# Encoder block on one core: z_b by rows as a third group per chunk, positions ahead of channels in the Fourier step, first norm folded into w_in, another hand-over to the experts

## The chip, the cores and the metric

The kernel runs on one core of one Trainium2 chip. The time is device time of one launch in microseconds (us). Three runs of the kernel before gave 1307.29, 1308.79 and 1309.45 us; the median is 1308.79 us. Engines are named as the profile names them: PE is TensorE's matrix multiply and PEld its weight load, DVE is VectorE, ACT is ScalarE, POOL is GpSimd, SP is SyncE, which issues most of the DMAs.

## The reference

One layer on 1024 tokens of width 1024, in float32. Cut to what matters here:

```python
xn  = rms_norm(x, norm1_g)                # x / sqrt(mean(x*x) + eps) * g
z   = xn @ w_in                           # (1024, 1536)
u, v = split(gelu(z[:, :1024]))           # 512 + 512 columns
v   = layer_norm(v, ln_g, ln_b)
A   = u * (w_s[h] @ v[chunk, :, h] + b_s) # per chunk of 128 tokens and head h of 64 columns
B   = real(fft2(z[:, 1024:].reshape(1024, 8, 64), axes=(positions, channels), norm='ortho'))
h   = x + concat(rms_norm(A, ga), rms_norm(B, gb)) @ w_out
hn  = rms_norm(h, norm2_g)
out = rms_norm(h + experts(hn) + shared_expert(hn), final_norm_g)
```

The experts are 64 gated MLPs (1024 to 256 to 1024), 8 per token; one shared MLP of the same size sees all tokens.

## The kernel before

Every engine has its own program, written out in order; semaphores join them. A chunk is 128 tokens (8 chunks). Precise products with large matrices are made of three single-rate products: an operand is split on ACT into a rounded part (`..._high`, type fp32r) and on DVE into what is left (`..._rest`), and PE adds high·high, high·rest and rest·high into one PSUM bank. Where no split is made, PE multiplies plain float32.

**First projection.** For each chunk DVE multiplies x by its inverse root mean square and by `g1_row` (`norm_x`, L1298); PE turns the result by eight transposes (`turn_x`, L505); ACT and DVE copy the two halves to `T`; ACT and DVE split that into `xt_high` and `xt_rest`. `z_a` (L522) makes 48 products for the u and v halves, 24 for each bank, and ACT writes them out through Gelu. For the first chunk the products go k by k as the split pieces of `w_in` become ready (`high_w_in` on ACT, `rest_w_in` on DVE). When all eight chunks are done, `z_b` (L558) multiplies the last 512 columns of `w_in` by `T` in plain float32, eight groups of eight instructions, in a layout with channels on the partitions. Four groups stand before and four behind the gating products.

**Gating.** `L578` multiplies `w_s` by v for each of eight heads; DVE multiplies by u (L1349); ACT squares the eight chunks, POOL makes the inverse roots, DVE scales (L1354), PE turns the chunks (L588) and ACT copies them to `T` (L1011).

**Fourier step.** DVE combines the four quarters of the positions (L1375 to L1388, the "butterfly", results in `U`). For five residues s0, PE multiplies by the channel table (`chan`, L606), ACT and DVE copy the bank to `V`, and PE multiplies by the position table (`posn`, L618). The result is squared (ACT), scaled to `yb` (POOL and DVE, two rows of chunks for s0 = 1 to 3), turned (`turn_b`), and copied to `T` (L1042). Between these, ACT and DVE split `w_out` piece by piece (L1023, L1427). Then `w_o` (L655) multiplies by `w_out`.

**Shared expert, hand-over, experts.** The shared expert's eight parts run while the router's tables are made. `shared_down(c)` is written out by ACT (`shared_out(c)`) into one of two buffers `ob[:, 0]` and `ob[:, 1]`, which SP stores; a buffer is written again when its store has landed. Then come 93 items of up to 128 gathered rows: turn the rows (`turn_item`), 24 products with gate and up weights (`gate_up`, L846), 12 with the down weights (`down`, L860), two transposes (`turn_h`, L868). The weights are loaded, split on ACT and DVE, and kept two experts deep. POOL gathers rows, copies the item's gate (`keep_gate`) and adds results with indirect DMAs. The order of the first items in PE's program is: `shared_down(6)`, `turn_item(0)`, `shared_down(7)`, `gate_up(0)`, `turn_item(1)`, `turn_h(0)`, `gate_up(1)`, `turn_item(2)`, `down(0)`, `turn_h(1)`, `gate_up(2)`.

Of the kernel before, what the change touches and what calls it, by code (L numbers as in the profile page):

```python
# [67 lines left out]
def build(nc, x, g1, w_in, ln_g, ln_b, wsT, bsT, ga, gb, w_out, g2, w_router, rbias, wg, wu, wd,  # L68
          sg, su, sd, dft_pos, dft_ch, gf, out, hn_d, y_d):
    ctx = ExitStack()  # L70
    with ctx:
# [29 lines left out]
        w_in_sb = place("w_in_sb", [P, KD, 3 * DA], F32, W_AT)  # L101

        w_in_high = place("w_in_high", [P, KD, 2 * DA], F32R, X_AT)
        w_in_rest = place("w_in_rest", [P, KD, 3 * DA], F32R, W_AT)
# [9 lines left out]
        U = place("U", [P, 8, 4, P], F32, W_AT + 32 * KB)  # L114
# [10 lines left out]
        ab = place("ab", [P, 2, 4, 512], F32, V_AT)  # L125
        yb = place("yb", [P, NC, DA], F32, V_AT)
        zT = place("zT", [P, 4, S], F32, Z_AT)
        rows = place("rows", [P, 2, D], F32, S_AT)
        dt = place("dt", [P, 2, 4, P], F32, R_AT)
        V = place("V", [P, 2, 4, 2, P], F32, S_AT)  # L130
        dpos = place("dpos", [P, 2, HALF + 1, P], F32, D_AT)
        swap = place("swap", [P, P], F32, D_AT + 5 * KB)
        sd_w = place("sd_w", [P, KF, D], F32, D_AT)
        sd_rest = place("sd_rest", [P, KF, D], F32R, D_AT)
        g1_row = place("g1_row", [P, D], F32, R_AT)
# [29 lines left out]
        dch = place("dch", [P, 3, 2, P], F32)  # L165
        C_AT = top[0] - 3 * KB
# [71 lines left out]
        def sem(name):  # L238
# [10 lines left out]
        s_sq, s_r1, s_xs, s_t1, s_t1a, s_t1d = (sem(n) for n in (  # L249
            "sq1", "rstd1", "xn_rows", "xn_tr", "xn_evac_act", "xn_evac_dve"))  # L250
        s_za, s_ge, s_ln, s_vp, s_zb, s_ze = (sem(n) for n in (
            "za_done", "gelu_done", "ln_step", "v_ready", "zb_done", "zT_ready"))
# [102 lines left out]
        def _(sp):  # L355
            sp.dma_start(x_ring[:, 0, :], x_v[0]).then_inc(s_x[0], 16)
            sp.dma_start(g1_row[:, :], spread(g1, D)).then_inc(s_g1, 16)
            w_in_v = w_in.rearrange("(p k) e -> p k e", k=KD)
            for k in range(KD):
                if k == 1:  # L360
                    sp.dma_start(x_ring[:, 1, :], x_v[1]).then_inc(s_x[1], 16)
                sp.dma_start(w_in_sb[:, k, 0:2 * DA], w_in_v[:, k, 0:2 * DA]).then_inc(s_wi[k], 16)

            def next_x(c):
                sp.wait_ge(s_xs, c - 1)
                sp.dma_start(x_ring[:, c % 2, :], x_v[c]).then_inc(s_x[c], 16)

            next_x(2)
            sp.dma_start(lng_row[:, :], spread(ln_g, DA)).then_inc(s_small, 16)
# [7 lines left out]
            next_x(4)  # L377
            sp.dma_start(w_in_sb[:, :, 2 * DA:], w_in_v[:, :, 2 * DA:]).then_inc(s_wib, 16)
            for c in range(5, NC):
                next_x(c)  # L380
# [4 lines left out]
            sp.wait_ge(s_za, 2 * NC)  # L385
            for c in range(NC):
                sp.dma_start(xh[:, c, :], x_v[c]).then_inc(s_x[c], 16)
            sp.dma_start(dpos[:, :, :, :], dft_pos).then_inc(s_dft, 16)
            sp.dma_start(dch[:, :, :, :], dft_ch).then_inc(s_dft, 16)

            sp.wait_ge(s_zb, 8)
# [109 lines left out]
        def _(pe):  # L501
# [7 lines left out]
            def turn_x(c):  # L509
                pe.wait_ge(s_xs, c + 1)  # L510
                if c >= 2:

                    pe.wait_ge(s_t1a, c - 1)
                    pe.wait_ge(s_t1d, c - 1)
                turn_rows(rows[:, c % 2, :], (0, 1) if c % 2 == 0 else (6, 7)).then_inc(s_t1, 1)

            def z_a_products(c, half, k):

                cols_ = slice(half * DA, (half + 1) * DA)
                high, rest = w_in_high[:, k, cols_], w_in_rest[:, k, cols_]  # L520
                for n, (x_, w_) in enumerate(((xt_high, high), (xt_high, rest), (xt_rest, high))):
                    mm = pe.matmul(ps[2 + 2 * (c % 2) + half][:, :], x_[:, c % 2, k, :], w_,  # L522
                                   start=(k == 0 and n == 0), stop=(k == KD - 1 and n == 2))
                return mm

            def z_a(c):

                pe.wait_ge(s_xth, c + 1)
                pe.wait_ge(s_xtl, c + 1)
                if c == 0:  # L530

                    for k in range(KD):
                        if k == 4:
                            turn_x(1)
                        pe.wait_ge(s_wih, k + 1)
                        pe.wait_ge(s_wil, k + 1)
                        for half in range(2):
                            mm = z_a_products(c, half, k)
                            if k == KD - 1:
                                mm.then_inc(s_za, 1)  # L540
                    return
                for half in range(2):
                    if c >= 2:
                        pe.wait_ge(s_ge, 2 * (c - 2) + half + 1)
                    for k in range(KD):
                        mm = z_a_products(c, half, k)
                    mm.then_inc(s_za, 1)

            def z_b(g):
                th, et = g // 4, g % 4  # L550
                if g == 0:
                    pe.wait_ge(s_wib, 32)
                if g < 4:
                    pe.wait_ge(s_ge, 2 * (NC - 2) + g + 1)
                else:
                    pe.wait_ge(s_ze, g - 3)
                for k in range(KD):
                    mm = pe.matmul(ps[2 + g % 4][:, :], w_in_sb[:, k, 2 * DA + et * P:2 * DA + (et + 1) * P],  # L558
                                   T[:, k, th * 512:(th + 1) * 512], start=(k == 0), stop=(k == KD - 1))
                mm.then_inc(s_zb, 1)  # L560
# [19 lines left out]
            for g in range(4, 8):  # L580
                z_b(g)
            pe.wait_ge(s_ya, NH)
            for c in range(NC):
                pe.wait_ge(s_yn, c + 1)
                if c >= 4:
                    pe.wait_ge(s_tae, c - 3)
                for k in range(4):
                    tr = pe.transpose(ps[free4[c % 4]][:, k * P:(k + 1) * P], u_sb[:, c, k * P:(k + 1) * P], ident[:, :])  # L588
                tr.then_inc(s_ta, 1)


            terms = {0: [(0, 0)], 4: [(1, 0)], 1: [(2, 0), (3, 2)], 2: [(4, 0), (5, 2)], 3: [(6, 0), (7, 1)]}

            def chan(s0):
                if s0 < 2:

                    pe.wait_ge(s_ze, 8)
# [5 lines left out]
                for pair in range(4):  # L603
                    bank = ps[2 + 2 * (s0 % 2) + pair // 2]
                    for n, (a, m) in enumerate(terms[s0]):
                        mm = pe.matmul(bank[:, (pair % 2) * 256:(pair % 2 + 1) * 256], U[:, a, pair, :],  # L606
                                       dch[:, m, :, :], start=(n == 0), stop=(n == len(terms[s0]) - 1))
                mm.then_inc(s_v, 1)

            def posn(s0):  # L610
                pe.wait_ge(s_va, s0 + 1)
                pe.wait_ge(s_vd, s0 + 1)
                if s0 < 2:
                    pe.wait_ge(s_tae, NC)
                else:
                    pe.wait_ge(s_yb, ROWS_AFTER[s0 - 2])
                for ri in range(2):
                    mm = pe.matmul(ps[s0 % 2][:, :], dpos[:, ri, s0, :], V[:, s0 % 2, :, ri, :],  # L618
                                   start=(ri == 0), stop=(ri == 1))
                mm.then_inc(s_y, 1)  # L620

            def turn_b(n):
# [5 lines left out]
                if n >= 2:  # L628
                    pe.wait_ge(s_tbe, n - 1)
# [30 lines left out]
            for s0 in range(HALF + 3):  # L660
                if s0 <= HALF:
                    chan(s0)
                if 1 <= s0 <= HALF + 1:
                    posn(s0 - 1)
# [165 lines left out]
            shared_down(6)  # L830
# [44 lines left out]
            def item(i, u, turn, now, before, last_one=False):  # L875
# [3 lines left out]
                if isinstance(i, int) and i == 1:  # L879
                    pe.wait_ge(s_y0, NC)  # L880
                if before:
# [29 lines left out]
            shared_down(NC - 1)  # L911
# [30 lines left out]
        def _(act):  # L942
# [12 lines left out]
            def evac_x(c):  # L955
                act.wait_ge(s_t1, c + 1)
                act.activation(T[:, 0:4, c * P:(c + 1) * P], ps[0 if c % 2 == 0 else 6][:, :].rearrange(
                    "p (k t) -> p k t", k=4), ACT.Copy).then_inc(s_t1a, 1)

            def gelu(c):  # L960
                for half, dst in enumerate((u_sb, v_sb)):
                    act.wait_ge(s_za, 2 * c + half + 1)
                    act.activation(dst[:, c, :], ps[2 + 2 * (c % 2) + half][:, :], ACT.Gelu).then_inc(s_ge, 1)

            def split_x(c):
                act.wait_ge(s_t1a, c + 1)
                act.wait_ge(s_t1d, c + 1)
                if c >= 2:
                    act.wait_ge(s_za, 2 * (c - 1))
                act.activation(xt_high[:, c % 2, :, :], T[:, :, c * P:(c + 1) * P], ACT.Copy).then_inc(s_xth, 1)  # L970

            def high_w_in(k):
                act.wait_ge(s_wi[k], 16)
                act.activation(w_in_high[:, k, :], w_in_sb[:, k, 0:2 * DA], ACT.Copy).then_inc(s_wih, 1)

            sq1(0)
            high_w_in(0)
            for c in range(NC):
                evac_x(c)
                split_x(c)  # L980
                if c == 0:
                    high_w_in(1)
                    high_w_in(2)
                    sq1(1)
                    for k in range(3, KD):
                        high_w_in(k)
                if c + 2 < NC:
                    sq1(c + 2)
                if c >= 1:
                    gelu(c - 1)  # L990
            gelu(NC - 1)


            def evac_z(g):
                act.wait_ge(s_zb, g + 1)
# [1036 lines left out]
```

## Time and profile before

| | us |
|---|---|
| median of three runs | 1308.79 |
| the profiled execution | 1309.23 |
| its span, first to last instruction | 1307.5 |
| PE busy in the span | 1274.9 |
| ACT, DVE, POOL busy | 772.1, 869.0, 458.5 |

The profiled execution's own time is 1.73 us longer than its span. The page's slices show a granted TensorE clock of nine tenths or more in all but one of 40 slices, and a DMA share of nine tenths or more from the middle of the span on. The chain of waits is followed back from the last instruction, so a stage in which PE stands on it from end to end is bound by PE, and the pieces between are the waits.

### The profile page before, as it was taken

How to read it: one execution, taken by the hardware profiler on the slowest of the kernel's cores; microseconds unless marked ns; L12 is line 12 of the kernel's file. 1: busy time of each engine (PE TensorE's matmuls, PEld its weight loads, DVE VectorE, ACT ScalarE, POOL GpSimd, SP SyncE). 2: the span in 40 equal slices, each digit the busy share in tenths (PEclk: the TensorE clock that was granted, in tenths of full speed). 3: DMA queues.
4: the chain of work that ended last, by engine and by line, in shares of the span. 5: the costliest groups of instructions: out<-in, count | busy, mean ns of one | idle time of the engine just before them, and what ended most of it. 6: DMA issues, size and time to landing. Idle time of an engine off the chain costs nothing.

```text
span 1307.5 us, 26949 instructions
## 1 busy us (share of the span) xinstructions
PE 1274.9 (98%) x6095; PEld 1036.4 (79%) x6096; DVE 869.0 (66%) x1228; ACT 772.1 (59%) x1083; POOL 458.5 (35%) x600
## 2 busy tenths in 40 slices
PE   6999999999998999999999999999999999999996
PEld 5885467888786888888888888888888888888885
DVE  5430464458864777677777677767767777677767
ACT  5321244224355777677776777767667777677763
POOL 2432301000021444444444444443434444444463
PEclk9999999999998999999999999999999999999999
DMA  9304032221356999999999999999999999999989
GB/s 336 107 1 161 0 129 97 97 97 65 123 205 243 285 344 330 330 322 320 334 329 297 329 326 347 323 330 338 334 333 316 325 341 326 314 326 318 350 243 257
DMA packets 81268, 337.65 MB, mean 258 GB/s; under 512 B 12624, under 2 KB 15696, under 8 KB 64592
## 3 DMA queue, kind: packets, MB, share of 16 engines
q1 hardware_dynamic: 53872, 251.19, 49.7%
q0 software_dynamic: 27360, 86.01, 27.1%
q8 instruction: 19, 0.31, 0.1%
q14 instruction: 17, 0.14, 0.0%
HBM read 288.59 MB, written 65.27 MB: 271 GB/s over the span
## 4 chain that ended last, share of the span: by engine, by line
PE 95%; DVE 2%; DMA 1%; ACT 1%; issue 0%; POOL 0%; POOLq 0%; SPq 0%; ACTq 0%; DVEq 0%
PE ps L846 39%; PE ps_out L860 20%; PE ps L505 7%; PE ps L522 7%; PE ps L655 6%; PE ps L558 4%; PE ps L706 3%; PE ps L868 2%; PE ps L900 1%; PE ps_out L688 1%; PE ps L606 1%; DMA y_rows_dram<-ob 1%; PE ps_out L734 1%; DMA g_row<-in_norm_g 0%; PE ps_out L900 0%; PE ps L734 0%
## 5 line engine op out<-in xcount | busy, mean ns | idle before, releaser
L846 PE MATMUL ps<-w_gu,xTh 128*128 x1488 | 470.7, 398 | 6.5 <-DVE xTl L1685 6.5
L1484 DVE TENSOR_TENSOR w_gu<-raw_gu,w_gu (+1 forms) x256 | 296.6, 1220 | 67.8 <-ACT w_gu L1153 67.5
L846 PEld LDWEIGHTS ps<-w_gu,xTh 128*128 128x128 f32 x1488 | 275.2, 189 | 60.4 <-issue 7.1
L846 PE MATMUL ps<-w_gu,xTl 128*128 x744 | 292.7, 393 | 0.0
L1153 ACT ACTIVATE w_gu<-raw_gu (+1 forms) x256 | 249.9, 1050 | 0.5 <-issue 0.5
L860 PE MATMUL ps_out<-w_dn,hTh 128*128 x744 | 242.3, 407 | 0.0
L1897 POOL DMA_INDIRECT y_rows_dram<-ob,idxs x90 | 146.2, 1624 | 147.2 <-ACT ob L1176 141.0
L1491 DVE TENSOR_TENSOR w_dn<-raw_dn,w_dn (+1 forms) x128 | 151.6, 1225 | 24.1 <-ACT w_dn L1157 20.4
L846 PEld LDWEIGHTS ps<-w_gu,xTl 128*128 128x128 f32 x744 | 140.6, 189 | 29.3
L860 PEld LDWEIGHTS ps_out<-w_dn,hTh 128*128 128x128 f32 x744 | 133.2, 189 | 25.3 <-issue 0.2
L860 PE MATMUL ps_out<-w_dn,hTl 128*128 x372 | 145.9, 392 | 0.0
L1881 POOL COPY gate<-Xg 128x1 f32 x92 | 47.9, 521 | 268.4 <-PE ps L505 174.9
L1685 DVE TENSOR_TENSOR xTl<-ps,xTh 128x512 fp32r<-128x512 f32 x186 | 119.4, 683 | 29.2 <-ACT xTh L1168 29.2
L1157 ACT ACTIVATE w_dn<-raw_dn (+1 forms) x128 | 128.6, 1055 | 3.9 <-issue 1.0
L1168 ACT ACTIVATE xTh<-ps 128x512 fp32r<-128x512 f32 x186 | 101.1, 595 | 46.0 <-PE ps L505 46.0
L1163 ACT ACTIVATE hs<-ps 128x256 f32<-128x256 f32 x93 | 35.7, 384 | 150.9 <-PE ps L846 150.9
L1870 POOL DMA_INDIRECT Xg<-hn_rows_dram,idxg x91 | 97.9, 1076 | 74.2 <-POOL idxg L1867 71.0
L1678 DVE SCALAR_TENSOR_TENSOR hh<-hs,gate,ps 128x256 f32<-128x256 f32 x93 | 44.3, 476 | 109.9 <-ACT hs L1163 109.9
L505 PEld LDWEIGHTS ps<-ident,Xg 128*128 128x128 f32 x736 | 96.0, 190 | 7.6
L505 PE MATMUL ps<-ident,Xg 128*128 128x128 f32 x736 | 96.4, 274 | 0.0
L1176 ACT ACTIVATE ob<-ps_out 128x1024 f32<-128x1024 f32 x92 | 93.9, 1021 | 0.0
L1812 POOL TENSOR_SCALAR rs<-ms 128x1 f32<-128x1 f32 x37 | 18.4, 497 | 208.0 <-ACT junk L945 206.9
(291 smaller groups left out, 1666.8 us busy)
## 6 DMA issues: line engine op xcount, KB each, us to landing
raw_gu<-in_w_gate SPq DMA_DIRECT2D x64, 1024.0 KB, 7.2
raw_gu<-in_w_up SPq DMA_DIRECT2D x64, 1024.0 KB, 11.0
raw_dn<-in_w_down SPq DMA_DIRECT2D x64, 1024.0 KB, 12.8
x_ring<-in_x SPq DMA_DIRECT2D x8, 512.0 KB, 5.1
w_in_sb<-in_w_in SPq DMA_DIRECT2D x8, 512.0 KB, 10.0
xh<-in_x SPq DMA_DIRECT2D x8, 512.0 KB, 7.4
w_out_sb<-in_w_out SPq DMA_DIRECT2D x1, 4096.0 KB, 12.9
hn_rows_dram<-rows SPq DMA_DIRECT2D x8, 512.0 KB, 2.6
```

Source lines behind the costliest of these rows:

```text
L505: last = pe.transpose(ps[banks[k // 4]][:, (k % 4) * P:(k % 4 + 1) * P], src[:, k:D:KD], ident[:, :])
L846: mm = pe.matmul(ps[3][:, :], x_[:, k, :], w_gu[:, bass.ds(at, 1), part, :, k, :], start=(k == 0 and part == 0 and x_ is xTh), stop=(k == ...
L860: mm = pe.matmul(ps[6 + half][:, :], h_[:, k, :], w_dn[:, bass.ds(at, 1), part, k, half * 512:(half + 1) * 512], start=(k == 0 and part == ...
L1153: act.activation(gu_part(w_gu[:, :, 0, :, :, :], at, m), gu_part(raw_gu, at, m), ACT.Copy).then_inc(s_hg, 1)
L1157: act.activation(w_dn[:, bass.ds(at, 1), 0, k, :], raw_dn[:, bass.ds(at, 1), k, :], ACT.Copy).then_inc(s_hd, 1)
L1168: act.activation(xTh[:, half * 4:half * 4 + 4, :], ps[1 + half][:, :].rearrange("p (k t) -> p k t", k=4), ACT.Copy).then_inc(s_xa, 1)
L1176: act.activation(ob[:, u, :], ps_out[:, :], ACT.Copy).then_inc(s_oa, 1)
L1484: dv.tensor_tensor(gu_part(w_gu[:, :, 1, :, :, :], at, m), gu_part(raw_gu, at, m), gu_part(w_gu[:, :, 0, :, :, :], at, m).bitcast(F32), AL ...
L1491: dv.tensor_tensor(w_dn[:, bass.ds(at, 1), 1, k, :], raw_dn[:, bass.ds(at, 1), k, :], w_dn[:, bass.ds(at, 1), 0, k, :].bitcast(F32), ALU.s ...
L1685: dv.tensor_tensor(xTl[:, part, :], ps[1 + half][:, :].rearrange("p (k t) -> p k t", k=4), xTh[:, part, :].bitcast(F32), ALU.subtract).the ...
L1870: gp.indirect_dma_start(out=Xg_first[:, :] if isinstance(i, int) and i == 0 else Xg[:, u, :], out_offset=None, in_=hn_d[:, :], in_offset=b ...
L1897: gp.indirect_dma_start(out=y_d[:, :], out_offset=bass.IndirectOffsetOnAxis(ap=idxs[:, u:u + 1], axis=0), in_=ob[:, u, :], in_offset=None, ...
```

## The change

- x is turned as it comes from memory. The inverse root is applied later, as the `scale` of the ACT instruction that writes a bank of z out. `g1` (as a column per contraction row, `g1_col`) is multiplied into `w_in` where that is split. `norm_x` and the copies to `T` are gone; the turned x is split straight from PSUM in two halves.
- z_b becomes a third group of 24 split products per chunk, with tokens on the partitions (`Z_GROUPS`: v, u, z_b). Its 512 columns of `w_in` are loaded early and split as well (`high_w_b`, `rest_w_b`). ACT writes the first four chunks out; for the last four DVE forms sum and difference with the first four straight from PSUM (`far_half`).
- The Fourier step multiplies by the position table first (`posn`, `U` as the weights, 256 columns) and by the channel table second (`chan`, `V` as the weights, 40 instructions of 128 columns in place of 10 of 512).
- The gating's normalisation and turning is interleaved with the first steps of the Fourier step. `w_out` and the second copy of x are loaded from the end of the z groups on. The split of `w_out` begins one step later (s0 = 2).
- Hand-over: ACT's `evac_xT(0)` stands ahead of `shared_out(6)`, and `shared_down(7)` and `shared_out(7)` move behind `turn_item(1)` and `evac_xT(1)`.

```diff
             def turn_x(c):
-                pe.wait_ge(s_xs, c + 1)
+                pe.wait_ge(s_x[c], 16)
...
+            def z(c, part):
+                pe.wait_ge(s_xth, 2 * c + 2)
+                pe.wait_ge(s_xtl, 2 * c + 2)
+                n = GROUP_NO[c, part]
+                if n >= 4:
+                    earlier = Z_GROUPS[n - 4]
...
+                for k in range(KD):
+                    mm = z_products(c, part, k)
+                mm.then_inc(s_za, 1)
...
-            for c in range(NC):
-                if 1 <= c < NC - 1:
+            first_z()
+            for c, part in Z_GROUPS[2:]:
+                if part == 1 and c + 1 < NC:
                     turn_x(c + 1)
-                z_a(c)
-            for g in range(4):
-                z_b(g)
+                z(c, part)
...
-            for g in range(4, 8):
-                z_b(g)
...
+                    mm = pe.matmul(bank[:, ...], U[:, a, pair * P:(pair + 1) * P],
+                                   dpos[:, s0, m:m + 2, :], ...)
...
+                for pair in range(4):
+                    for ri in range(2):
+                        mm = pe.matmul(ps[s0 % 2][:, pair * P:(pair + 1) * P], V[:, s0 % 2, pair, ri, :], dch[:, ri, :], ...)
...
+            def evac(c, part):
+                act.wait_ge(s_za, GROUP_NO[c, part] + 1)
+                act.wait_ge(s_r1, c + 1)
+                to, how = ((u_sb, ACT.Gelu), (v_sb, ACT.Gelu), (zb, ACT.Copy))[part]
+                act.activation(to[:, c, :], ps[2 + GROUP_NO[c, part] % 4][:, :], how, scale=rs[:, 0, c:c + 1]).then_inc(s_ge, 1)
...
-                if 1 <= s0 <= KD // 2:
-                    high_w_out(2 * s0 - 2)
-                    high_w_out(2 * s0 - 1)
+                if 2 <= s0 <= KD // 2 + 1:
+                    high_w_out(2 * s0 - 4)
+                    high_w_out(2 * s0 - 3)
...
+                fly(dv.scalar_tensor_tensor(out=a[:, c - HALF, :], in0=far, scalar=rs[:, 0, c:c + 1], in1=near, op0=ALU.mult, op1=ALU.add))
+                fly(dv.scalar_tensor_tensor(out=near, in0=far, scalar=rs[:, 0, c:c + 1], in1=near, op0=ALU.mult, op1=ALU.subtract))
...
             sp.dma_start(x_ring[:, 0, :], x_v[0]).then_inc(s_x[0], 16)
-            sp.dma_start(g1_row[:, :], spread(g1, D)).then_inc(s_g1, 16)
+            sp.dma_start(g1_col[:, :], g1.rearrange("(p k) -> p k", k=KD)).then_inc(s_g1, 16)
...
+            sp.wait_ge(s_za, len(Z_GROUPS))
+            sp.dma_start(dpos[:, :, :, :], dft_pos).then_inc(s_dft, 16)
             for c in range(NC):
                 sp.dma_start(xh[:, c, :], x_v[c]).then_inc(s_x[c], 16)
-            sp.wait_ge(s_zb, 8)
             sp.dma_start(w_out_sb[:, :, :], w_out.rearrange("(k p) d -> p k d", p=P)).then_inc(s_wo_in, 16)
...
             shared_out(5)
+            act.wait_ge(s_tab, 1)
+            evac_xT(0)
             shared_out(6)
-            act.wait_ge(s_tab, 1)
-            second = expert(1)
-            evac_xT(0)
-            shared_out(NC - 1)
...
+Z_GROUPS = [(0, 0), (0, 1), (1, 1), (1, 0), (0, 2), (1, 2)] + [(c, part) for c in range(2, 8) for part in (1, 0, 2)]
```

Three places in the engines' programs follow. In brackets stand the semaphores that an instruction waits for.

DVE of the kernel before, between the last layer norm and the first copy of `V`: gating (L1349), gating's scaling (L1354), then the butterfly (L1375 on; three more such quarters are left out).

```order
L1349 SCALAR_TENSOR_TENSOR u_sb<-ps,bsp,u_sb 128x8x64 [waits sgu_done,small_in]
...
L1354 SCALAR_TENSOR_TENSOR u_sb<-u_sb,rs,ga_row 128x512 [waits rstda] x8
L1375 TENSOR_TENSOR ab<-zT 128x512 [waits zT_ready]
L1376 TENSOR_TENSOR ab<-zT 128x512
...
L1384 TENSOR_TENSOR U<-ab 128x1024 [waits butterfly]
...
L1411 COPY V<-ps 128x512 [waits V_done,butterfly]
```

The same place of the changed kernel.

```order
L1359 SCALAR_TENSOR_TENSOR za_far<-ps,rs,zb 128x512 [waits rstd1,z_group_done]
L1361 SCALAR_TENSOR_TENSOR zb<-ps,rs,zb 128x512 [waits butterfly]
...
L1385 TENSOR_TENSOR dt<-zb 128x512 [waits butterfly]
...
L1387 TENSOR_TENSOR U<-za_far 128x1024
...
L1390 TENSOR_TENSOR U<-za_far 128x1024 [waits butterfly]
...
L1400 SCALAR_TENSOR_TENSOR u_sb<-ps,bsp,u_sb 128x8x64 [waits z_evac_act,sgu_done,small_in,butterfly]
...
L1412 COPY V<-ps 128x512 [waits V_done]
L1405 SCALAR_TENSOR_TENSOR u_sb<-u_sb,rs,ga_row 128x512 [waits rstda] x2
...
L1405 SCALAR_TENSOR_TENSOR u_sb<-u_sb,rs,ga_row 128x512 [waits rstda] x6
```

The whole butterfly has moved ahead of the gating on DVE, and the gating's scaling now stands around the first copies of `V`.

PE of the kernel before, from the gating products to the Fourier step (L578 gating, L558 z_b, L588 turning of the gating, L606 channel table).

```order
L578 MATMUL ps<-v_sb,wsp 128x512 [waits small_in,v_ready]
...
L578 MATMUL ps_out<-v_sb,wsp 128x512 [waits ya_ready] x2
L558 MATMUL ps<-T,w_in_sb 128x512 [waits zT_ready]
...
L588 MATMUL ps<-ident,u_sb 128x128 [waits ya_normed,ya_ready]
...
L606 MATMUL ps<-dch,U 128x256 [waits butterfly,w_in_uv_then_other_in1,zT_ready]
```

The same place of the changed kernel (L573 gating, L602 position table, L615 channel table, L583 turning of the gating).

```order
L524 MATMUL ps<-w_b_high,xt_rest 128x512
...
L573 MATMUL ps<-v_sb,wsp 128x512 [waits small_in,v_ready]
...
L573 MATMUL ps_out<-v_sb,wsp 128x512 [waits ya_ready] x2
L602 MATMUL ps<-dpos,U 128x256 [waits w_in_uv_then_other_in1,butterfly,z_far_half_combined,z_evac_act]
...
L615 MATMUL ps<-dch,V 128x128 [waits ya_ready,V_evac_dve,V_evac_act]
...
L583 MATMUL ps_out<-ident,u_sb 128x128 [waits ya_ready,ya_normed]
```

No z_b product stands any more between the gating products and the Fourier step.

ACT of the kernel before, at the hand-over (L1138 and L1140 `shared_out`, L1168 `evac_xT`, L1157 split of the first down weights).

```order
L1138 ACTIVATE ob<-ps_out 128x1024 [waits shared_stored0,shared_down]
...
L345 TENSOR_LOAD tab [waits tables_ready]
...
L1168 ACTIVATE xTh<-ps 128x512 [waits x_tr]
...
L1140 ACTIVATE ob<-ps 128x512 [waits shared_stored1,shared_down]
...
L1157 ACTIVATE w_dn<-raw_dn 128x1024 [waits gate_kept,down_landed]
```

The same place of the changed kernel (L1189 `evac_xT`, L1159 and L1161 `shared_out`, L1178 the split, L1184 the first item's Silu).

```order
L1189 ACTIVATE xTh<-ps 128x512 [waits x_tr,tables_ready]
...
L1159 ACTIVATE ob<-ps_out 128x1024 [waits shared_stored0,shared_down]
L1178 ACTIVATE w_dn<-raw_dn 128x1024 [waits gate_kept,down_landed]
...
L1184 ACTIVATE hs<-ps 128x256 [waits gate_up]
L1189 ACTIVATE xTh<-ps 128x512 [waits x_tr]
...
L1161 ACTIVATE ob<-ps 128x512 [waits shared_stored1,shared_down]
```

The copy of the first item's turned rows has moved ahead of the instruction that waits for a store, and the split of the first down weights still stands behind it.

## Rows read from the trace of the kernel before

**Rows 1.** The page's chain that ended last: shares by engine.
```profile
PE 95%; DVE 2%; DMA 1%; ACT 1%; issue 0%; POOL 0%; POOLq 0%; SPq 0%; ACTq 0%; DVEq 0%
```

**Rows 2.** Chain in order of time, first projection: start us, length us, what.
```profile
1.28 5.61 DMA g_row<-in_norm_g
...
8.43 1.96 PE ps L505 x8
...
13.62 8.03 PE ps L522 x24
...
63.44 0.88 PE ps_out L505 x8
64.32 10.93 PE ps L522 x48
```

**Rows 3.** Timeline of ACT, first 40 us: start, length, engine, line, tiles, [idle before].
```profile
4.30 1.06 ACT L945 ACTIVATE junk<-x_ring 128x1024 bf16<-128x1024 f32 x1 [2.18 <-DMA x_ring<-in_x]
...
8.71 1.06 ACT L974 ACTIVATE w_in_high<-w_in_sb 128x1024 fp32r<-128x1024 f32 x1 [3.27 <-DMA w_in_sb<-in_w_in]
```

**Rows 4.** Chain in order of time, from the first z_b group to `w_o`.
```profile
109.73 27.47 PE ps L558 x64
137.20 1.72 PE ps L578 x4
...
144.06 27.48 PE ps L558 x64
...
183.50 3.45 PE ps L606 x16
...
205.69 5.70 PE ps L655 x24
```

**Rows 5.** Timeline of DVE, 143 to 180 us: gating and butterfly.
```profile
143.24 1.61 DVE L1349 SCALAR_TENSOR_TENSOR u_sb<-ps_out,bsp,u_sb 128x512 f32<-128x512 f32 x2
146.66 0.75 DVE L1354 SCALAR_TENSOR_TENSOR u_sb<-u_sb,rs,ga_row 128x512 f32<-128x512 f32 x1 [1.80 <-POOL rs L1814]
148.17 0.75 DVE L1354 SCALAR_TENSOR_TENSOR u_sb<-u_sb,rs,ga_row 128x512 f32<-128x512 f32 x1 [0.76 <-POOL rs L1814]
...
174.12 1.23 DVE L1384 TENSOR_TENSOR U<-ab 128x1024 f32<-128x1024 f32 x1
...
179.42 1.29 DVE L1380 SCALAR_TENSOR_TENSOR U<-dt,ab 128x512 f32<-128x512 f32 x2
```

**Rows 6.** ACT's groups by line and shape, 0 to 330 us: busy, mean ns, idle before.
```profile
L1042 ACT ACTIVATE T<-ps_out 128x512 f32<-128x512 f32 x8 | 8.4, 1136 | 4.6 <-PE ps_out L633 4.6
...
L1023 ACT ACTIVATE w_out_high<-w_out_sb 128x1024 fp32r<-128x1024 f32 x8 | 8.0, 1057 | 0.3 <-DMA w_out_sb<-in_w_out 0.3
...
L945 ACT ACTIVATE junk<-u_sb 128x512 bf16<-128x512 f32 x8 | 5.0, 630 | 7.3 <-DVE u_sb L1349 7.1
...
L1011 ACT ACTIVATE T<-ps 128x512 f32<-128x512 f32 x4 | 2.2, 626 | 0.0
```

**Rows 7.** DMA issues, 0 to 240 us: count, KB each, median us to landing.
```profile
w_out_sb<-in_w_out SPq DMA_DIRECT2D x1, 4096.0 KB, 12.9
w_in_sb<-in_w_in SPq DMA_DIRECT2D x1, 2048.0 KB, 11.6
```

**Rows 8.** Chain in order of time, hand-over.
```profile
383.19 9.71 DMA y_rows_dram<-ob
...
396.20 7.92 PE ps L846 x24
...
407.26 7.36 PE ps L846 x24
```

**Rows 9.** Waits of all engines, 370 to 480 us: total, times, longest us.
```profile
PE ps L846 <- DVE xTl L1685: 6.5, 2, 4.8
```

**Rows 10.** Timeline at the hand-over, PE and ACT.
```profile
387.63 1.04 PE L505 MATMUL ps<-ident,Xg_first 128*128 128x128 f32 x8
...
395.81 2.03 ACT L1157 ACTIVATE w_dn<-raw_dn 128x1024 fp32r<-128x1024 f32 x2
```

More of the change, by code:

```diff
@@ L953, in sq1, with split_x @@
                 square(x_ring[:, c % 2, :], D ** -0.5, 0, c, s_sq)
-            def evac_x(c):
+            def split_x(c):
                 act.wait_ge(s_t1, c + 1)
[L957 to L963, printed above, removed]
@@ L976, in _ @@
[L976 to L995, printed above, removed]
-                act.activation(zT[:, g % 4, (g // 4) * 512:(g // 4 + 1) * 512], ps[2 + g % 4][:, :],
-                               ACT.Copy).then_inc(s_ze, 1)
@@ new lines, in _ @@
+            split_x(0)
+            for k in range(KD):
+                high_w_in(k)
+                if k == 2:
+                    sq1(0)
+            split_x(1)
+            sq1(1)
+            for m in range(4):
+                high_w_b(m)
+            for c, part in Z_GROUPS[0:4]:
+                evac(c, part)
+            evac(0, 2)
+            split_x(2)
+            sq1(2)
+            evac(1, 2)
+            for c in range(2, NC):
+                if c + 1 < NC:
+                    split_x(c + 1)
+                    sq1(c + 1)
+                for part in (1, 0, 2):
+                    if (c, part) in ON_ACT:
+                        evac(c, part)
@@ L1205, in item @@
                 evac_h(i)
-                if not (isinstance(i, int) and i == 0):
+                if isinstance(i, int) and i == 0:
+                    second = expert(1)
+                    with act.If(second[0] > 0):
+                        act.wait_ge(s_rg, second[1] + 1)
+                        split_gu(second[2], range(GU_PARTS))
+                else:
                     evac_out(i - 1, (u - 1) % TURN, turn if u else turn - 1)
@@ new lines, in _, with fly, far_half @@
+            steps = [0]
+            def fly(*instructions):
+                for ins in instructions:
+                    steps[0] += 1
+                    ins.then_inc(s_bf, 1)
+                dv.wait_ge(s_bf, steps[0])
+            a, b = za_far, zb
+            dif, tot = dt[:, 0, :], dt[:, 1, :]
+            def far_half(c):
+                dv.wait_ge(s_za, GROUP_NO[c, 2] + 1)
+                dv.wait_ge(s_r1, c + 1)
+                near, far = zb[:, c - HALF, :], ps[2 + GROUP_NO[c, 2] % 4][:, :]
+                fly(dv.scalar_tensor_tensor(out=a[:, c - HALF, :], in0=far, scalar=rs[:, 0, c:c + 1], in1=near,
+                                            op0=ALU.mult, op1=ALU.add))
+                fly(dv.scalar_tensor_tensor(out=near, in0=far, scalar=rs[:, 0, c:c + 1], in1=near,
+                                            op0=ALU.mult, op1=ALU.subtract))
+                dv.sem_inc(s_ze, 1)
@@ new lines, in turned @@
+            def turned(j, r):
+                fly(*(dv.scalar_tensor_tensor(out=U[:, j + im, :], in0=part, scalar=r, in1=b[:, 2 * im, :],
+                                              op0=ALU.mult, op1=ALU.add)
+                      for im, part in ((0, dif), (1, tot))))
+            rest_x(0)
+            for k in range(KD):
+                rest_w_in(k)
+            rest_x(1)
+            for m in range(4):
+                rest_w_b(m)
+            norm_v(0)
+            rest_x(2)
+            norm_v(1)
@@ new lines, in _ @@
+            for c in range(2, NC):
+                if c + 1 < NC:
+                    rest_x(c + 1)
+                norm_v(c)
+                if c >= HALF:
+                    far_half(c)
+            fly(dv.tensor_tensor(dif, b[:, 1, :], b[:, 3, :], ALU.subtract),
+                dv.tensor_tensor(tot, b[:, 1, :], b[:, 3, :], ALU.add),
+                dv.tensor_tensor(U[:, 6:8, :], a[:, 0:2, :], a[:, 2:4, :], ALU.add))
+            fly(dv.tensor_tensor(U[:, 0, :], U[:, 6, :], U[:, 7, :], ALU.add))
```

361 lines of the change are left out of this document (171 added, 190 removed).

## The prediction

> **What bounds the kernel now.** I read the page's chain first: PE carries 95% of it [rows 1], so a microsecond less of PE work or of PE standing still is a microsecond less of time, and work on other engines counts only where PE waits for it. Then I read the chain in order of time in three places. At the start PE does nothing useful until 13.62 us: the g1 row lands at 6.89, DVE normalises, eight turns take 1.96, and the copies and splits follow [rows 2]. From there to 171.54 it is PE without a gap: 48 products of a chunk in 10.93, so 24 in 5.46, and z_b in two stretches of 27.5 for 64 rows [rows 2, 4]. From 171.54 to the first product with w_out at 205.69, 34.15 us, PE shares the chain with DVE and ACT [rows 4]. At the hand-over a store of 9.71 us holds ACT, and PE waits 6.5 us in two pieces [rows 8, 9]. The reader is to see that the change touches all four places, and no others.
>
> **Front.** x has landed by 4.30 [rows 3]. PE can turn it at once: 1.96 brings us to 6.3 [rows 2]. Two half copies on ACT at 0.63 [rows 6] end at 7.5. The first piece of w_in landed at 8.71 behind x and the g1 row [rows 2, 3]; the row's 512 KB are gone and 4 KB take their place, so I expect the piece about when the row came, at 6.9. Then ACT's pass of 1.06 ends at 8.6 [rows 3], and a DVE pass over 1024 columns, 1.23 [rows 5], at 9.8. The first product comes at 9.8 in place of 13.62: 3.8 us won. If the piece still lands at 8.71 the sum is 11.0 and the gain 2.6; those are my bounds, up to 4.3 if copies overlap a little. The seven pieces behind it follow at a DVE pass each, 1.25, while PE needs 1.37 for a piece's six products, so PE stays the slower one.
>
> **z_b.** Before: 54.95 in two stretches [rows 4]. After: eight groups of 24 products at 5.46 [rows 2], 43.7. That is 11.2 us less. Each chunk now costs ACT two half copies, a square and two or three bank copies (some 4.5 us) and DVE two half subtractions, a layer norm and, for four chunks, two passes from PSUM (some 4.5), beside 17.3 us of PE (0.88 of turns and three groups). PE has four banks in turn, so a copy may come 16 us late; I cost these at nothing. The new load of 2 MB for z_b is issued when the first square is done, about 14 us. It took 11.6 before [rows 7], so it lands at 25.6; ACT's eight half passes and DVE's lag end it near 31.5. The first z_b group wants it at 36: PE has by then (from 9.8) 14.4 us as before for its first two groups, one set of turns and two groups. The cover is 4.5 us. The z groups then end at 149.6 (109.73 - 3.8 + 43.7).
>
> **Fourier stretch.** Count from 149.6. Before, this work took 34.15 plus the 6.87 of the gating products (four times 1.72, [rows 4]), which stood between the z_b groups: 41.0. Now step by step.
> - DVE goes first through the last `far_half` (two passes, 1.6), difference and sum (1.3) and the rest of the butterfly, which took 6.6 from L1384 to the end of the last L1380 pair [rows 5]: 9.5. Only then comes the gating's product on DVE, 0.8 [rows 5].
> - PE has four banks for eight gating products. It makes four by 3.4, then stands until 10.3. I see such a pause in the hand-over: after 4.8 us of waiting the next 24 products took 7.92 in place of 5.46, and after the shorter wait 7.36 [rows 8, 9]; which I read as the 1.2 GHz level at first and 2.4 GHz later. So I add 2.4: the eighth gating product ends at 16.1.
> - `posn(0)`, four instructions at 0.43 [rows 4], ends at 17.8; ACT copies it at 18.4. In ACT's program the eight squares of the gating stand behind that copy. At 0.63 and the read-out of the sum [rows 6] I take 0.75 each: 24.4. DVE's scaling follows at 1.51 per chunk [rows 5], to 31.5, and is not later than ACT.
> - From 24.4 ACT sets the pace: four copies to V at 0.6, four squares at 0.7, eight copies of the turned gating at 0.63, five strided copies to T at 1.14, six w_out passes at 1.06 and one part of the concatenation at 0.63 [rows 6]: 22.9. I add 2.5 where ACT needs a bank that PE is still filling, and 1.5 for DVE's last w_out pass and subtraction behind it: 51.3.
> So `w_o` starts at 51.3 where 41.0 was: 10.3 us lost. Bounds: with no half rate and no wait of ACT, 46. At the other end PE's work after 10.3 is 33.7 (3.4 gating; 32 instructions at 0.43; 40 at a quarter of 0.86, as many columns as the ten of 512 before; 60 turns at 0.11, swaps double), and if ACT's 12 us for T and w_out lay beside none of it: 58.4. I take 51.3, since those passes did lie beside PE before. w_out's load is covered: at the rate of its row (4 MB in 12.9, [rows 7]) position table, x and w_out, 9.4 MB, take at most 28.9, and the first w_out pass is due near 35. From `w_o` on PE works through as before.
>
> **Hand-over.** PE's work from the end of `shared_down(5)` is the same in both kernels, in another order. What stood there was 6.5 of waiting [rows 9] and the half-rate excess, 7.92 + 7.36 - 10.93 = 4.35 [rows 2, 8]: 10.8. Now PE turns item 0 at 384.9 on the old clock (387.63 less one `shared_down` of 2.7, [rows 10]), ACT copies it before the instruction that waits, and `gate_up(0)` starts when `shared_down(6)` ends. It goes on to 397.6: 0.9 + 2.7 + 5.5 + 0.9 + 2.7. ACT, meanwhile, is let go by the store at 392.9 [rows 8], writes a part out (1.0), splits the down weights (2.0, [rows 10]) and only then makes item 0's Silu, 396.3. DVE's down-weight passes end near 397.4, gate product and subtraction of item 1 at 399.2. So PE waits 2.0 in all before `gate_up(1)` and `gate_up(2)`. 10.8 - 2.0 = 8.8 won. Bounds: 5, if the rows of item 0 land only at 387.6 or if POOL, which copies item 1's gate after the last shared store has landed (9.7 after an issue at 398.8), makes `gate_up(2)` wait 1.7 longer; 10.5 at best. Weights loaded from then on have slack: PE waits for no load in these 110 us [rows 9].
>
> **Sum.** 3.8 + 11.2 - 10.3 + 8.8 = 13.5 less. The profiled execution took 1309.23, 0.4 above the median of the runs, so 1295.7; I say 1296.
>
> **Rivals.**
> - *The Fourier stretch is a chain of hand-offs* (15%). ACT, DVE and POOL pass each bank on, and nothing lies beside PE: 58.4, so 1303. For it: in the changed order turns of the gating, squares and copies share ACT with V. Against: from the second such step at 183.50 to `w_o` it took 22.2 before, six w_out passes included [rows 4].
> - *PE stays at half rate through that stretch, and the change is slower* (6%). Place: between the fifth gating product and `w_o`. If every wait on ACT lets the clock fall again, 33.7 of work takes 67.4, the stretch 77.7 and the whole 1322. It decides from 67.4 us for the stretch on (41.0 + 23.8 won elsewhere + 2.6). Against it: before, PE waited there too, and eight instructions still took 3.45 [rows 4], the full rate. The Trainium skill (TensorE: Matmul & The Clock Gate, "HAM oscillation") speaks for it: pauses drop the clock to half, and work in bursts pays the restart each time. By that rule the trace agrees for the two pauses of the hand-over and not for the short waits of this stretch.
> - *The split z_b columns come late* (6%). If the 2 MB land only at 36 us, behind pieces of w_in, x and the small rows on the same queue, splits end near 42, PE stands 6 and loses 2.4 at half rate: 1304. Against: the queue moved 4 MB in 12.9 [rows 7].
> - *The hand-over gives only 5* (10%): 1299.5.
> - *Better than I say*, Fourier at 46 and 10.5 at the hand-over (6%): 1289.
>
> **How the numbers follow.** The forecast itself has 57%, with 1291 to 1300. A difference of 0.2%, 2.6 us, is about what a measurement of this kernel can tell from none. The chain of hand-offs and the late columns lie just inside "faster", and a few us on top of them make "same"; the slow Fourier stretch is "slower", with a little for what I have not seen. Faster 0.85, same 0.08, slower 0.07. The range 1288 to 1305 leaves out the half-rate case and the ends of two others.
>
> **What the profile will show.** First product near 10 us; z groups that end near 150 without a PE gap; DVE's butterfly ahead of the gating, PE standing some 7 us there; `w_o` near 201, 5 earlier than before; no wait of 4 us before `gate_up(0)`, `gate_up(2)` 14 earlier than 418.5. I am wrong if PE waits inside the z groups, if w_out's landing ends a wait, or if the stretch from the last z group to `w_o` is far from 51.

## The result, and the profile after

The changed kernel took 1297.09 us in the median of four executions, beside 1309.12 for the kernel before, also in the median of four: a ratio of 0.9912 (95% interval 0.9892 to 0.9932), or 12.0 us less; 1296.0 was predicted. The four are 1295.87, 1296.66, 1297.51 and the profiled one, 1299.9, the longest. A later second set of five, beside nine runs of the kernel before (again 1309.12), gave 1296.69, a ratio of 0.9912 (0.9899 to 0.9926), and a profile of an execution of 1296.47. The two profiles differ in one place, so both are shown. Starts in us, as the chain of waits has them:

| point of the program | before | predicted | changed, 1299.9 us | changed, 1296.5 us |
|---|---|---|---|---|
| first product | 13.62 | 9.8 | 10.36 | 10.65 |
| end of the z groups | - | 149.6 | 149.92 | 149.82 |
| first product of `w_o` | 205.69 | 201.0 | 201.58 | 201.05 |
| `gate_up(2)` | 418.52 | about 404.5 | 408.77 | 405.22 |
| end of the span | 1307.5 | - | 1298.2 | 1294.7 |

The chain of waits of the first profile, in order of time (start, length, what; x24 means that 24 instructions are merged), in four pieces: front and z groups, gating, Fourier stretch, hand-over.

```profile
1.75 5.97 DMA w_in_sb<-in_w_in
7.75 1.16 ACT w_in_high L980
8.93 1.30 DVE w_in_rest L1332
10.36 7.94 PE ps L524 x24
...
65.49 16.36 PE ps L524 x72
...
117.22 32.70 PE ps L524 x144
149.95 0.76 DVE za_far L1359
...
160.27 3.78 PE ps L573 x4
164.05 2.43 PE ps_out L573 x4
166.48 5.18 PE ps L602 x24
171.66 1.78 PE ps L615 x16
173.45 0.87 PE ps_out L583 x8
174.32 3.47 PE ps L602 x16
...
190.12 0.69 ACT junk L951 x2
...
198.48 2.36 DVE w_out_rest L1453 x2
200.84 0.61 DVE cat_rest L1431
...
201.58 5.69 PE ps L654 x24
...
379.18 12.07 DMA y_rows_dram<-ob
...
397.58 7.29 PE ps L850 x24
...
408.77 1.39 PE ps L850 x6
```

Against [rows 2, 4]: the front is one load, one ACT pass and one DVE pass, and the three z groups of a chunk cost 16.36 (at 65.49, and twice that at 117.22), with nothing but turns between them. The two stretches of 27.5 for z_b are gone. In their place DVE's combinations and butterfly stand alone in the chain from 149.95 to 160.27. From there PE carries the chain without a gap up to the second positions piece, 174.32 to 177.79. Behind it PE and ACT take turns in the chain, and from 190.12 to 201.45 ACT and DVE stand in it without PE. PE itself, behind its 6.9 us wait, waits only 3.6 us up to `w_o`. This is seen in PE's waits, from two windows of that profile, 149 to 202 and 370 to 480 us (engine, line, what it waited for: us, times, longest):

```profile
PE ps L573 <- DVE u_sb L1400: 6.9, 1, 6.9
PE ps L654 <- DVE cat_rest L1431: 1.5, 1, 1.5
PE ps_out L583 <- ACT T L1020: 0.9, 2, 0.5
PE ps_out L632 <- ACT T L1020: 0.8, 1, 0.8
PE ps L615 <- issue: 0.4, 1, 0.4
...
PE ps L872 <- DVE hh L1704: 2.2, 1, 2.2
PE ps L850 <- DVE xTl L1711: 1.0, 1, 1.0
```

The two waits of [rows 9], 4.8 and 1.7 us, are gone; 2.2 and 1.0 stand there now. The windows of the same profile give PE's busy time and the granted clock between these points (window, length, PE busy and its instructions, granted clock as a share of 2.4 GHz, DMA share, GB/s):

```profile
149.92:160.27 10.35, 3.43 (x8) 0.92 0.90 349
160.27:166.48 6.21, 6.21 (x9) 0.59 1.03 413
166.48:201.58 35.10, 31.47 (x217) 1.00 0.38 152
...
396.50:405.80 9.30, 8.29 (x34) 0.82 0.76 278
```

After the 6.9 us wait the second half of the gating products runs at 0.59, most of it at the 1.2 GHz level, and then the clock is back. The same happens once more at the hand-over in this execution. In the second profile it does not; its chain there:

```profile
384.19 5.60 PE ps L850 x24
...
390.67 2.77 PE ps L739 x12
393.46 0.60 ACT ob L1161
...
394.57 5.85 DMA y_rows_dram<-ob
...
401.96 1.14 DVE w_gu L1510
...
405.22 4.81 PE ps L850 x20
```

Here the copy of shared chunk 6, which waits for chunk 4's store, began at 388.54, 9.9 us after that store's issue at 378.65, and no longer holds the chain. In the first profile the store took 12.07, where before it took 9.71 [rows 8].

### The profile page after: what moved, and what is told of

Same layout as the page of the kernel before. It is cut to its first block, busy times and chain, and to the rows that moved or that the text cites. A ratio compares the mean times of both kernels' runs of the same rounds, so it can differ in the third digit from the quotient of the medians.

```text
span 1298.2 us, 27241 instructions
## 1 busy us (share of the span) xinstructions
PE 1264.8 (97%) x6219; PEld 1051.4 (81%) x6220; DVE 855.0 (66%) x1222; ACT 774.0 (60%) x1087; POOL 454.8 (35%) x600
## 4 chain that ended last, share of the span: by engine, by line
PE 94%; DVE 2%; ACT 1%; DMA 1%; issue 0%; POOL 0%; SPq 0%; POOLq 0%; ACTq 0%; DVEq 0%
PE ps L850 39%; PE ps_out L864 20%; PE ps L524 10%; PE ps L506 7%; PE ps L654 6%; PE ps L711 3%; PE ps L872 2%; PE ps L906 1%; PE ps_out L693 1%; PE ps L602 1%; DMA y_rows_dram<-ob 1%; PE ps_out L739 1%; DMA w_in_sb<-in_w_in 0%; PE ps_out L906 0%; PE ps L739 0%
## 5 line engine op out<-in xcount | busy, mean ns | idle before, releaser
L1178 ACT ACTIVATE w_dn<-raw_dn (+1 forms) x128 | 128.5, 1054 | 3.0 <-SPq L444 0.4
L1189 ACT ACTIVATE xTh<-ps 128x512 fp32r<-128x512 f32 x186 | 101.1, 596 | 45.2 <-PE ps L506 45.2
L1184 ACT ACTIVATE hs<-ps 128x256 f32<-128x256 f32 x93 | 35.8, 384 | 143.0 <-PE ps L850 143.0
L1838 POOL TENSOR_SCALAR rs<-ms 128x1 f32<-128x1 f32 x37 | 14.7, 396 | 211.2 <-ACT junk L951 210.3
```

Of the source, the lines that this page charges most:

```text
L1178: act.activation(w_dn[:, bass.ds(at, 1), 0, k, :], raw_dn[:, bass.ds(at, 1), k, :], ACT.Copy).then_inc(s_hd, 1)
L1189: act.activation(xTh[:, half * 4:half * 4 + 4, :], ps[1 + half][:, :].rearrange("p (k t) -> p k t", k=4), ACT.Copy).then_inc(s_xa, 1)
```

## The experiments

Ratios are against the kernel before, run on the same chip. For the hand-over one figure is used throughout: the time from the first product of `w_o` to `gate_up(2)`, which leaves out what was won ahead. It is 212.83 before, 207.19 and 204.17 in the two profiles of the changed kernel.

**The new hand-over alone.** The kernel before with that part of the diff only (PE's `shared_down(6)` and `(7)`, ACT's `evac_xT(0)`, `shared_out(6)`, `(7)` and the second expert's split). 

> The kernel before with only the new order of the hand-over between the shared expert and the first items (shared products of chunk 7 behind gate and up of item 0; on ScalarE the copies of chunks 6 and 7 behind item 0's rows; the second expert's split behind item 0). Theory, from the trace of the changed kernel: the new order wins 5.7 us there, since it takes away the 4.8 and 2 us waits for item 0's remainders and puts in a 2.2 us wait for item 0's gated rows (ScalarE stands 8 us for a store's landing) and half-rate products behind it. So about 1303.4 (1302 to 1305). Rival, the prediction's term: the order is worth 8.8 us by itself, and the 3 us that are missing come from what the other three parts did to the state that the stage starts in: about 1300.3.

Measured: 1300.95, ratio 0.9944 (0.9931 to 0.9958), 7.3 us less. The interval holds both figures (5.7 and 8.8); the trace decides for the rival's: from `w_o` to `gate_up(2)` it takes 203.91, 8.9 less than before. PE's timeline (the bracket is its wait and what ended it):

```profile
398.77 0.44 PE L867 MATMUL ps<-ident,hh 128*128 128x128 f32 x2 [0.35 <-DVE hh L1680]
400.22 0.73 PE L845 MATMUL ps<-w_gu,xTh 128*128 x2 [1.01 <-DVE xTl L1687]
```

The waits are 0.35 and 1.01 where the first profile of the changed kernel had 2.2 and 1.0, and the 24 products of `gate_up(1)` took 5.73, not 7.29.

**The old hand-over in the changed kernel.** The same lines the other way. 

> The changed kernel with the old order of the hand-over: the other three parts alone. Theory, parts that add up: the first projection 3.3, the z_b groups 11.2 and the Fourier stretch -10.7 leave 4 us of gain ahead of the shared stage, and the order of the hand-over is worth what it won in the trace of the changed kernel, 5.7: about 1303 (1302 to 1305). Rival: the order is worth the predicted 8.8 and something else behind it took 3 back, so that without it the time goes up by 8.8, about 1306.

Measured: 1305.88, ratio 0.9982 (0.9973 to 0.9991), 2.4 us less than before. Its waits are those of [rows 9] again:

```profile
392.93 1.22 PE L851 MATMUL ps<-w_gu,xTh 128*128 x2 [4.88 <-DVE xTl L1709]
404.23 0.73 PE L851 MATMUL ps<-w_gu,xTh 128*128 x2 [1.72 <-DVE xTl L1709]
```

`w_o` starts at 202.18, 3.5 earlier than before; the hand-over takes 213.3, 0.5 more; and the stretch behind it loses another 1.2 (from `gate_up(2)` to the end of the span 890.2, 889.0 before). The profiled execution, 1307.44, is the slowest of the eleven. The rival's 1306 held: without the new order the hand-over is 9.1 longer than in the second profile (213.3 - 204.2). What it left open, why the first profile showed 5.6, is the next run's question; why 1.2 was lost behind it stays open. The two halves, 7.3 and 2.4, add up to 9.7, and the whole is 12.0 to 12.4; the intervals overlap, so no interplay is shown.

**The changed kernel again.** No edit. 

> The changed kernel once more, beside the others on one chip. In its first profile chunk 4's store of the shared rows took 12.1 us to land and gate and up of item 1 began 3.6 us behind chunk 7's shared products and at half rate; in the kernel before with the new hand-over alone that store took 10.2 us and the products began 1.8 us behind, at full rate. Theory 1: the long landing belongs to that one execution, and the order of the hand-over is worth what it is worth alone: gate and up of item 2 near 405.5 instead of 408.8 (before 418.3), less the 4 us won ahead of it 8.8 to 9, and about 1296 in time. Theory 2: the earlier start of the stage makes the landing long each time: 12 us again, gate and up of item 2 near 408.8, about 1297.

Theory 2 is out, since the landing is not long each time: the store landed in 9.9 and `gate_up(2)` started at 405.22, as theory 1 has it. The time, 1296.69, lies between the two. How often the long landing comes, two profiles cannot tell. From `w_o` on the hand-over wins 8.7 (212.83 - 204.17), about as it does alone (8.9). One of these five executions took 1300.74 and the rest 1295.82 to 1297.41; whether the long landing is what made that one longer was not profiled.

**The store out of ACT's way.** In the program of ACT, with `shared_out(7)` already there:

```diff
             evac_xT(0)
-            shared_out(6)
             act.wait_ge(s_rd, 1)
             act.wait_ge(s_gt, 1)
             split_dn(1)
...
                 if isinstance(i, int) and i == 0:
+                    shared_out(NC - 2)
                     shared_out(NC - 1)
```

> The changed kernel with ScalarE's copy of shared chunk 6, which waits for the landing of chunk 4's store, put behind the split of the first down weights, item 0's Silu and item 1's rows. Theory: that landing (12.1 us here) is what holds item 0's gated rows and so gate and up of item 1: without it the transposes follow chunk 7's shared products at once, gate and up of item 1 starts 3.3 us earlier and at full rate (1.9 us more), about 1292 (1291 to 1294). Rival: the copies of chunks 6 and 7 then come too late for the down products of item 0, which wait for both in the same bank, and the wait only moves there: 1296 to 1298, as the changed kernel.

Measured: 1302.3, ratio 0.9951 (0.9938 to 0.9965). Half of the theory came true: `gate_up(1)` started at 393.36, with no gap behind chunk 7's shared products and at full rate. What was lost stands in the chain behind it:

```profile
394.82 7.47 DMA y_rows_dram<-ob
402.29 4.70 issue
406.99 0.40 DVE hh L1704
...
408.97 7.77 PE ps L850 x24
```

POOL copies the gate of item 1 only when the last shared store has landed (402.29), and in this profile not before 406.71; for the time between, the chain shows nothing that POOL waited for. What it did in these 4.4 us stays open. PE waited 4.7 us for the gated rows, and the 24 products of `gate_up(2)` took 7.77 instead of 5.48. The rival was right that the wait only moves, but it named the wrong place and thought it free: the changed kernel is 5 us faster.

**POOL's waits put later, alone and with the store.** POOL awaits the shared stores only ahead of its first addition of an item's rows:

```diff
-            gp.wait_ge(s_shst[0], 16 * 4)
-            gp.wait_ge(s_shst[1], 16 * 4)
             turn_of_items(0)
...
+                if isinstance(i, int) and i == 1:
+                    gp.wait_ge(s_shst[0], 16 * 4)
+                    gp.wait_ge(s_shst[1], 16 * 4)
                 if not (isinstance(i, int) and i == 0):
                     add_rows(i - 1, ...)
```

(The three waits for the first copies of the rows move with them.) 

> The changed kernel with POOL's waits for the shared stores put behind the gate of item 1 alone, one look. Theory: in the changed kernel the gate (405.4) and the Silu (404.9 to 405.3) of item 1 came at the same time, so that the wait for the stores was hidden there by the late start of gate and up: no more than 1 us. Rival: it is what decides, and gate and up of item 2 comes 3 us earlier or more, less than 9 us ahead of which gate and up of item 1 starts.

> The changed kernel with two edits: ScalarE's copy of shared chunk 6 behind item 1's rows (as in store_later), and POOL's waits for the landing of all shared stores put from ahead of the gate of item 1 to ahead of the first addition of an item's rows, which is what needs them. Theory: in store_later gate and up of item 1 began at once and at full rate, and the 5 us were then lost to POOL, which took the gate of item 1 only behind the last store's landing (4.7 us wait of the gated rows, half rate behind it). Without that gate and up of item 2 follows that of item 1 by 9.9 us, as in the other profiles without a wait: near 403.3 at the same output projection (changed kernel 408.8), about 1292 (1291 to 1294). Rival: the down products of item 0 wait for the copy of chunk 7's shared rows or for the split weights instead, and it stays within 1.5 us of the changed kernel.

Alone, in a single execution of 1296.45: 203.79 from `w_o` to `gate_up(2)`, 0.4 less than the second profile, as expected. With the store: 1296.67, ratio 0.9903 (0.9888 to 0.9918), no different from the changed kernel. `gate_up(1)` again followed at once, but the theory's 9.9 to the next one came out as 11.6. The chain names why:

```profile
399.33 1.05 ACT w_gu L1174
...
403.22 0.64 DVE w_gu L1510
404.35 0.47 DVE hh L1704
```

ACT and DVE split the next expert's gate and up weights there, and item 1's gated rows queue behind them. So some 204 us is what this order gives: with or without either wait, six profiles, those of the next two runs among them, lie between 203.79 and 204.17.

**Gating ahead of the butterfly.** The eight gating operations of DVE ahead of `dif`, `tot` and the rest, and ACT's squares ahead of `evac_v(0)`. 

> The changed kernel with VectorE's eight gating operations put ahead of the butterfly (behind the last z_b group's two combinations), and ScalarE's eight squares of the gated rows ahead of its first V eviction. Theory 1: after the first positions product the Fourier stretch goes at the pace of ScalarE, VectorE and the chain of inverse roots on POOL (1.5 us a chunk, 169 to 181), so that 6 us of squares and the roots beside the butterfly come off it: output projection 5 to 7 us earlier, about 1291. Theory 2: TensorE's wait behind the butterfly (6.9 us) and its half rate after it set the end; both only move from the gating products to the first positions product, which cannot start before the butterfly's end, 6 us later than now less the squares that no longer follow: within 1.5 us of the changed kernel, 1296 to 1298.5. Theory 3: half rate after a wait of some 9 us makes the positions and channels products the limit: slower than the changed kernel, 1299 or more.

Measured: 1294.17, ratio 0.9890 (0.9875 to 0.9905). `w_o` starts at 198.13, 3.4 earlier than in the first profile of the changed kernel: too little for theory 1, too much for theories 2 and 3. PE's timeline:

```profile
155.24 1.88 PE L573 MATMUL ps_out<-v_sb,wsp 128*128 128x512 f32 x4
161.12 7.11 PE L602 MATMUL ps<-dpos,U 128*128 128x256 f32 x24 [4.00 <-DVE U L1396]
...
170.72 3.62 PE L602 MATMUL ps<-dpos,U 128*128 128x256 f32 x16
...
198.13 0.47 PE L654 MATMUL ps<-w_out_high,cat_high 128*128 128x512 f32 x1 [1.54 <-DVE cat_rest L1431]
```

The wait is 4.0 now and still brings the half rate: 7.11 for 24 instructions that took 5.18 in the changed kernel (0.75 granted from 161.1 to 168.0). Count from the third positions product, `posn(2)`: 170.72 to 198.13 is 27.4. In the changed kernel it is 27.4 too (174.16 to 201.58 in its timeline). There ACT's squares end at 174.73, 0.6 behind the start of `posn(2)`; here they end at 164.00, 6.7 ahead of it. So ACT's squares did not hold that stretch.

**The first positions product beside the gating.** On PE `posn(0)` between the sixth and the seventh gating product and `chan(0)` ahead of `posn(1)`; on DVE in this order (operands shortened; the last list says how many of DVE's additions each positions product waits for):

```diff
+            fly(U[6:8] = a[0:2] + a[2:4])
+            fly(U[0] = U[6] + U[7])
             for h in range(NH):
+                if h == 6:
+                    evac_v(0)
                 ...
-            fly(dif, tot, U[6:8])
-            fly(U[0])
+            fly(dif, tot)
             turned(2, R8)
...
-TERMS_AFTER = [12, 14, 15, 18, 16]
+TERMS_AFTER = [10, 14, 15, 18, 16]
```

> The changed kernel with the start of the Fourier stretch in another order: on VectorE the two additions for U's first block, six gating operations, the first V eviction, two gating operations, the rest of the butterfly; on TensorE the first positions product between the sixth and the seventh gating product, and the first channels product ahead of the second positions product. ScalarE's order is that of the changed kernel. In gating_first TensorE was at work for nearly all of the 37 us from the first positions product (161.1) to the output projection, so theory 1, that its products now set the end: the first positions and channels products (3.6 us) lie beside the gating and butterfly, and the 1.8 us of half rate go with the shorter wait: output projection at 194 to 196 against 198.1 in gating_first and 201.6 in the changed kernel; about 1291. Theory 2, that ScalarE's pace with its squares behind the first V eviction sets it, as in the changed kernel: no more than gating_first, 198 to 201, 1294 to 1297.

Theory 1's figures held: `w_o` at 195.75, and 1291.35, ratio 0.9864 (0.9849 to 0.9879), below the interval of the changed kernel on the same chip (0.9899 to 0.9926). This is the fastest version here, 5.3 us below the changed kernel and 17.8 below the kernel before.

```profile
154.28 1.98 PE L617 MATMUL ps<-v_sb,wsp 128*128 128x512 f32 x4 [1.09 <-DVE u_sb L1405]
156.10 1.89 PE L597 MATMUL ps<-dpos,U 128*128 128x256 f32 x8
...
160.64 2.02 PE L610 MATMUL ps<-dch,V 128*128 128x128 f32 x16 [0.94 <-DVE u_sb L1405]
163.17 3.69 PE L597 MATMUL ps<-dpos,U 128*128 128x256 f32 x16 [0.51 <-DVE U L1371]
...
168.34 3.62 PE L597 MATMUL ps<-dpos,U 128*128 128x256 f32 x16
```

No wait ahead of `w_o` is over 1.1 us (the one at `w_o` is 1.5 in all of these kernels), and the granted clock is 1.00 throughout (150 to 195.7). `posn(2)` starts at 168.34, and `w_o` follows 27.4 later, a third time. ACT's squares stand behind `evac_v(0)` again, as in the changed kernel, and end at 166.60, 1.7 ahead of `posn(2)`.

## Why the prediction was right

- **The sum.** 13.5 less was predicted, 12.0 and 12.4 measured. By the chain 13.3 of it had arrived at `gate_up(2)` in the second profile (418.52 - 405.22), and 0.5 was lost between there and the end. No run has the front or z_b alone: their shares are read from the chain.
- **Front.** 3.8 predicted, 3.3 and 3.0 won: the size was off. The first piece of w_in landed at 7.72, between the 6.9 taken and the 8.71 kept as the bound. ACT's pass took 1.16, not 1.06 [rows 3]: it now reads a scale for each partition. The Trainium skill (ScalarE: Activation LUTs, "What ACT_TABLE_LOAD costs") puts each such operand at some 93 ns, and the trace agrees. DVE's pass took 1.30, not 1.23 [rows 5].
- **z_b.** Right in each step: 24 products in 5.45, the groups' end at 149.92 for 149.6. The load for z_b landed at 24.6 (25.6 predicted), its split ended near 31.4 (31.5), and PE waited for nothing between its first product groups and 149.9.
- **Fourier stretch.** 51.3 predicted; 51.66 and 51.23 measured. Of the 10.6 by which the first is longer than the 41.0 of before, 6.9 are PE's wait for DVE's butterfly and gating, and 2.8 the half rate behind it. The steps up to the squares came out too: butterfly and combinations until 159.4 (9.5), a wait of 6.9, half rate for 2.8 (2.4), gating products done at 16.6 (16.1), squares done at 24.8 (24.4). The step that failed is the reason of the next one, "From 24.4 ACT sets the pace". ACT waited seven times behind the squares, 5.4 us in all, and in three kernels, with the squares done 0.6 behind the start of `posn(2)`, 1.7 ahead and 6.7 ahead of it, the time from there to `w_o` stayed at 27.4. PE's work makes up most of it: PE waits only 3.6 of these 27.4 us, and is busy 31.47 of the 35.10 from 166.48 on. That PE alone sets the pace is not shown: at the end, from 190.12 on, ACT works without a pause and ACT and DVE hold the chain, and PE waits 1.5 for them at `w_o`. The prediction's upper bound had the better frame, PE's own work of 33.7 behind the wait (34.9 by the windows, without the half rate): 10.35 + 33.7 + 2.8 of half rate + 3.6 of short waits is 50.5. That both reckonings give some 51 is chance, and only the second one says what to change: take the wait away, as first_positions did.
- **Hand-over.** 8.8 predicted; 8.7 in the second profile, 8.9 alone, 5.6 in the first profile. The prediction's two waits of 2.0 in all are 1.8 there (1.01 and 0.77). Its path, the store's landing that holds ACT, stands in the chain of handover_alone (10.19, and 0.35 of wait) and set the time in the execution in which the landing took 12.07: 2.2 us more of landing than in the second profile cost 3.0, since the half rate came back for the wait that it made. Elsewhere the splits of the next weights and the last store's landing (5.85 in place of the 9.7 that the bound took) end close together.
- **The rivals.** PE at half rate through the Fourier stretch needed a clock that falls at each short wait; it fell behind waits of 6.9 and 4.0 and stayed up behind those of 1.5 and less, so 1322 was far off. By the rule that the prediction cites from the Trainium skill (TensorE: Matmul & The Clock Gate, "HAM oscillation"), that work in bursts pays the restart each time, this stretch of the changed kernel pays it once. The chain of hand-offs did not come: from `posn(2)` on PE waited 3.6 in 27.4. The split z_b columns did not come late. The rival of only 5 at the hand-over came near in the first profile (5.6), but through ACT's wait for a store, not through late rows or POOL.

## What to carry to other kernels

When several engines are busy in one stretch, moving one engine's work out of it tells whether that engine sets the time; a sum that fits one engine does not. A long wait of the matmul engine costs its length and the half rate behind it, so fill it with any product whose operands are already there, even one of a later stage. Before taking a wait away, find what ends next on each engine: here POOL's wait for the stores and the splits of the next weights ended at the same time, and taking the first away won 0.4 us.

## What the runs showed of the hardware

A 512 KB store to DRAM, issued behind two loads of 1 MB on the same queue, landed in 9.7 to 10.2 us in seven of the eight profiles in which ACT waits for it, and in 12.07 in one, of a program that shows 9.9 in its other profile. What makes it long now and then is open; a wait with a few us to spare in one profile may be the last to end in the next. A wait of 2.2 us and one of 1.0 close behind it were enough for 24 products to take 7.29 instead of 5.5, while 0.35 and 1.01 in the same place were not. In the kernel before and in old_handover a wait of 1.72, behind ten transposes, was enough as well: the 24 products behind it took 7.36.
